# Two low-part tiles of a split fp32 product start at other offsets in SBUF

**Profiler page.** One profiled execution on the slowest core, in us unless ns is written; L12 is line 12 of the kernel. 1 busy time (PEld: TensorE's weight loads), 2 busy tenths in 40 slices (PEclk: granted clock), 3 DMA queues, 4 the chain that ended last, 5 costly groups with the idle time before them and its releaser, 6 DMA issues.

```text
span 2836.0 us, 48142 instructions
## 1 busy us (share of the span) xinstructions
PE 2564.6 (90%) x20220; PEld 2459.5 (87%) x20220; DVE 1680.8 (59%) x2562; ACT 1299.6 (46%) x1880; POOL 374.1 (13%) x190
## 2 busy tenths in 40 slices
PE   8999788987999999998889979999887899868998
PEld 8999677975999999997788859999875899856998
DVE  6656545566566666555555585666554676554774
ACT  5446432542444454465225434454433665434663
POOL 0013212420000000032223210000000241000430
PEclk9999888986999999998889989999996899987998
DMA  6665300630656666554005505566450465521553
GB/s 210 188 184 150 89 1 1 188 110 1 191 176 194 185 186 192 179 153 138 1 1 146 152 1 161 182 213 187 151 151 1 126 194 182 153 69 60 161 186 116
DMA packets 391477, 376.37 MB, mean 133 GB/s; under 512 B 24919, under 2 KB 390365, under 8 KB 391261
## 3 DMA queue, kind: packets, MB, share of 16 engines
q1 hardware_dynamic: 390128, 371.71, 43.5%
q10 hardware_dynamic: 1132, 1.58, 0.2%
HBM read 372.14 MB, written 1.06 MB: 132 GB/s over the span
## 4 chain that ended last, share of the span: by engine, by line
PE 81%; DVE 11%; ACT 6%; issue 2%; DMA 0%; DVEq 0%; ACTq 0%; SPq 0%
PE psum L659 22%; PE psum L660 21%; PE psum L661 21%; PE psum L1123 4%; PE psum L1114 3%; DVE w_lo L522 2%; ACT w_hi L513 1%; DVE psum L898 1%; PE psum L1128 1%; PE psum L2197 1%; PE psum L1586 1%; PE psum L2171 1%; PE psum L2176 1%; ACT scores L2210 1%; PE psum L1190 0%
## 5 line engine op out<-in xcount | busy, mean ns | idle before, releaser
L659 PE MATMUL psum<-x_hi,w_hi 128*128 128x256 f32 (+1 forms) x3936 | 1117.5, 284 | 64.9 <-DVE x_lo L727 27.3
L660 PE MATMUL psum<-x_lo,w_hi 128*128 128x256 f32 (+1 forms) x3936 | 1110.4, 282 | 0.0
L661 PE MATMUL psum<-x_hi,w_lo 128*128 128x256 f32 (+1 forms) x3936 | 1109.7, 282 | 0.0
L522 DVE TENSOR_TENSOR w_lo<-raw,w_hi 128x1024 fp32r<-128x1024 f32 (+1 forms) x602 | 717.6, 1200 | 645.1 <-ACT w_hi L513 643.1
L513 ACT CAST w_hi<-raw 128x1024 fp32r<-128x1024 f32 (+1 forms) x720 | 722.6, 1025 | 384.3 <-PE psum L661 361.5
L659 PEld LDWEIGHTS psum<-x_hi,w_hi 128*128 128x128 f32 (+1 forms) x3936 | 754.5, 192 | 74.5 <-issue 32.7
L661 PEld LDWEIGHTS psum<-x_hi,w_lo 128*128 128x128 f32 (+1 forms) x3936 | 754.0, 192 | 0.4
L660 PEld LDWEIGHTS psum<-x_lo,w_hi 128*128 128x128 f32 (+1 forms) x3936 | 750.0, 191 | 0.8
L522 POOL TENSOR_TENSOR w_lo<-raw,w_hi 128x1024 fp32r<-128x1024 f32 x118 | 289.9, 2457 | 1974.9 <-ACT w_hi L513 1974.9
L659 PE MATMUL psum<-hid_hi,w_hi 128*128 128x256 f32 x1056 | 296.0, 280 | 0.6 <-DVE hid_lo L2371 0.6
L660 PE MATMUL psum<-hid_lo,w_hi 128*128 128x256 f32 x1056 | 295.9, 280 | 0.0
(11 more groups left out here) (324 smaller groups left out, 3423.4 us busy)
## 6 DMA issues: line engine op xcount, KB each, us to landing
raw<-in_w_in SPq DMA_DIRECT2D x448, 256.0 KB, 3.1
raw<-in_ffn_w_in SPq DMA_DIRECT2D x352, 256.0 KB, 3.4
raw<-in_ffn_w_out SPq DMA_DIRECT2D x176, 256.0 KB, 3.3
raw<-in_w_up SPq DMA_DIRECT2D x176, 256.0 KB, 3.3
raw<-in_w_down SPq DMA_DIRECT2D x88, 256.0 KB, 3.1
raw<-in_ssm_w_branch SPq DMA_DIRECT2D x64, 256.0 KB, 3.2
raw<-in_dn_w_branch SPq DMA_DIRECT2D x32, 256.0 KB, 3.0
raw<-in_w_out SPq DMA_DIRECT2D x32, 256.0 KB, 3.1
```

The costliest lines, as they stand in the source:

```text
L522: eng.tensor_tensor(k.lo[b % RING][:, 0:n], k.raw[b % RING][:, 0:n], k.hi[b % RING][:, 0:n].bitcast(F32), ALU.subtract).then_inc(k.lo_made ...
L659: nc.tensor.matmul(out, wh, xh, start=start, stop=False, skip_group_check=True)
L660: nc.tensor.matmul(out, wh, xl, start=False, stop=False, skip_group_check=True)
L661: return nc.tensor.matmul(out, wl, xh, start=False, stop=stop, skip_group_check=True)
```

**Timings so far.**

| | before |
|---|---|
| median of 3 runs | 2839.62 us (2820.01 to 2842.86) |
| profiled execution, its own time | 2837.34 us |
| span of its records | 2836.0 us |
| PE busy | 2564.6 us (90%) |
| PEld busy | 2459.5 us (87%) |
| DVE busy | 1680.8 us (59%) |
| ACT busy | 1299.6 us (46%) |
| POOL busy | 374.1 us (13%) |
| mean granted TensorE clock | 0.922 |
| chain that ended last | PE 81%, DVE 11%, ACT 6%, issue 2% |
| of it L659, L660, L661 | 22%, 21%, 21% |

**Computes.**

```python
def swiglu(x, w_in, w_out):                       # D_MODEL 1024, D_FF 2816
    gate, up = jnp.split(x @ w_in, 2, axis=-1)
    return (jax.nn.silu(gate) * up) @ w_out

def first_block(x, ...):
    for l in range(DEPTH):                        # DEPTH 2
        h = h + 0.5 * swiglu(rms_norm(h, ffn1_norm[l]), ffn1_w_in[l], ffn1_w_out[l])
        u = rms_norm(h, mix_norm[l])
        (z_s, xbc, dt_s, qkv, z_d, b_d, a_d, gate_s, gate_d) = jnp.split(u @ w_in[l], ...)
        ...
        h = h + merged @ w_out[l]
        h = h + 0.5 * swiglu(rms_norm(h, ffn2_norm[l]), ffn2_w_in[l], ffn2_w_out[l])
    return rms_norm(h, final_norm)

def second_block(x, ...):
    for l in range(DEPTH):
        x = x + rms_norm_2(hybrid_mixer(rms_norm_2(x, ...), ...), ...)
        x = x + rms_norm_2(conv_ffn(rms_norm_2(x, ...), ...), ...)
    return x
```

**Modification.**

```diff
     k.h, k.tmp = m.put("h", [P, ND, S]), m.put("tmp", [P, ND, S])
-    k.xh, k.xl = m.put("x_hi", [P, ND, S], F32R, 192), m.put("x_lo", [P, ND, S], F32R, 192)
+    k.xh, k.xl = m.put("x_hi", [P, ND, S], F32R, 192), m.put("x_lo", [P, ND, S], F32R, 0)
     k.scale, k.ones = m.put("rs", [P, 2, S]), m.put("ones", [P, P])
...
-    k.hid_h, k.hid_l = m.put("hid_hi", [P, NF, S], F32R, 192), m.put("hid_lo", [P, NF, S], F32R, 192)
+    k.hid_h, k.hid_l = m.put("hid_hi", [P, NF, S], F32R, 192), m.put("hid_lo", [P, NF, S], F32R, 448)
     late = m.at
```

**Effect.** New time over old: 1.0109, so slower.

| | before | after |
|---|---|---|
| median of 5 runs | 2830.9 us (2814.54 to 2842.86) | 2860.85 us (2853.22 to 2869.03) |
| ratio, with 95% interval | | 1.0109 [1.0058, 1.0161] |
| profiled execution, its own time | 2837.34 us | 2853.22 us |
| span of its records | 2836.0 us | 2851.9 us |
| PE busy | 2564.6 us | 2582.4 us |

A forecast was written before the change was run, and what follows sets the result against it. The prediction took TensorE's matrix stream to bound the kernel. Its 4,960 products streaming x_lo or hid_lo, at 0 ns extra each, summed to 0 us, so it forecast 2,838 us, range 2,805 to 2,868.

The forecast's parts named there:

- TensorE's stream of split products bounds the kernel there: Where the change acts, TensorE's matrix stream was said to bound: PE 90% busy, 81% of the chain of waits.
- no instruction or wait changes: Across the kernel, the change was said to remove no instruction, transfer or wait, only to move x_lo and hid_lo.
- VectorE's making of x_lo: VectorE writes x_lo 80 times at 480 ns; a tenth more on all 80 was put at 4 us.
- hid_lo at 448 is harmless: Products streaming hid_lo, moved by 256 bytes: an offset of 448 was said to stream no differently, 0 ns each.
- the step that failed: In TensorE's products, moving operands on a whole KB and 192 bytes past it were said to take 118 ns alike.
- 4,960 x 0 ns: Sum over the 3,904 + 1,056 products that stream x_lo or hid_lo: no added time each, 0 us in all.
- The mis-sized term: The added time of all 4,960 TensorE products streaming x_lo or hid_lo, claimed to be 0 us.
- The stated way to the slower side: High part at 192 alternating with low part elsewhere costs each of 4,960 low products some 10 ns: 50 us, 2,888 us.
- the stated range: Whole kernel's time forecast between 2,805 and 2,868 us, around 2,838 us; runs before spread from 2,820 to 2,843.
- no measurable change: Whole kernel forecast to stay at 2,838 us; within 1% was given a chance of 0.68.
- slower by over 1%: Whole kernel's time rising by more than 1%, given a chance of 0.17.

**Why the prediction was wrong.**

The main cause of the slowdown: the change puts x_lo at the same offset within a KB as the weights that TensorE loads, and in the long streams a product whose moving tile shares the weights' offset takes 120 ns from start to start. The x stream (the products that stream x_hi or x_lo) had a quick pace of 113.4 ns in 156 of its 440 undisturbed blocks of 24 products before the change. After it no block has it, most run at 117.9 ns with each x_lo product at 120.0, and 135 blocks run at 119.3 ns. One product of 120.0 ns in three and two of 113.4 would give 115.6 ns (an estimate from these paces), so the quick pace is out of reach while x_lo shares the weights' offset. With x_lo alone moved the kernel took 2863.39 us, 1.0143 [1.0113, 1.0173] of the kernel before as timed beside it; with hid_lo alone, 1.0012 [0.9983, 1.0040]. With the weights moved to 192 bytes past a KB, where x lies, the x products took 120 ns each (2900.28 us); with x on KBs and the weights at 192 they took 117.8 ns, in few blocks 113.3 (2864.15 us).

- Right: that TensorE's stream of split products bounds the kernel there, that no instruction or wait changes, and that VectorE's making of x_lo does not matter. That took 480 ns before and after, with 27.3 us of TensorE's waits in both.
- Right: that hid_lo at 448 is harmless. Alone it moved nothing that can be measured.
- Wrong, the step that failed: "a moving operand on a whole KB, and one 192 bytes past it, stream equally fast", and so a sum of 4,960 x 0 ns. It rested on 18 products of x at 60 us and 9 of the latent tiles (the attention layers' narrower product, on whole KBs), both at 118 ns. First, one stretch of x was taken for all of it. The trace of before had x at 444 products in 50 us at 550 to 600 us, beside 427 at 60 to 110 us, so x at 192 had a quicker pace that the latent tiles had never shown. Second, the latent tiles were no control: their few products showed 118 ns before, 120 with both parts of x on KBs, and with the weights moved away once 113 and once 118, at offsets of their own that never changed. That they agreed with x at 118 ns was a coincidence and said nothing of x.
- The mis-sized term: in place of 0 us stand about 20 us in the profiled executions (1999.4 to 2019.7 us between starts), 16.5 of them from the lost quick pace by 156 x 24 x 4.42 ns. The medians differ by 30 us. How many blocks are quick differs from one execution to the next; with hid_lo alone moved it was 281, and losing these would cost 29.8 us by the same product (an estimate).
- The stated way to the slower side (a low part at another offset than the high part costs each low product 10 ns, 2,888 us) had the right sign and the wrong reason. With both parts of x on whole KBs, hence no difference between them, the kernel was slower still, 1.0212 [1.0189, 1.0236]. Its size was too large: it counted 1,056 products of hid_lo, which cost nothing, and two thirds of the blocks of x had the middle pace of 117.8 ns before. In the blocks that run near that pace after, an x_lo product does take 120.0 ns, but the two others of the triple take 117.1 and 116.3, and the mean stays at 117.9.
- The time landed inside the stated range, 2860.85 us in 2,805 to 2,868, but that range was as wide as it was because the runs before spread. The forecast was no measurable change, and the ratio is 1.0109 [1.0058, 1.0161]; slower by over 1% had been given a chance of 0.17.

The Trainium skill's page "TensorE: Matmul & The Clock Gate", section "Step-by-step: what each phase is for", says that TensorE has two independent read ports into SBUF, so that loading the next weights takes no read bandwidth from the running product. The runs here differ: the x products take 120.0 ns where weights and moving tile lie at equal offsets, and 113.3 or 117.8 ns where they don't. So the pace of loads and products together does depend on the two addresses, and the measurement decides; no view shows the ports themselves.

What stays open: why the same stream settles at the quick pace after some stalls and at the middle one after others. In executions with the same x, 156 and 281 blocks were quick, and no run was made to settle it. With x on KBs and the weights at 192 the 120 ns were gone and still only 17 blocks were quick, so that the quick pace returns once the offsets differ is not shown, and x_hi at 192 with x_lo on a KB and the weights at a third offset was not run. Where the 119.3 ns of the 135 blocks come from is open too. That the two reads meet in the memory is the plainest reading of the offsets, but no view shows the memory itself.

**What to carry to other kernels.**

Compare paces, not durations: count products in equal windows along the whole stream (427 against 444 in 50 us, at a mean duration that moved by 2 ns), before one stretch is taken for the rest. When a tile of SBUF is moved, look at which other operand the same engine reads at the same time; by itself neither 0 nor 192 past a KB brought the 120 ns here, sameness with the weights' offset did. And a control is one only if it differs from the case in nothing but the thing asked.

**What the runs showed of the hardware.**

- A stream of fp32r products of 128x128 by 128x256, each with its own weight load, starts one every 113.3 or 117.8 ns at the upper clock where x or the hidden rows lie off the weights' offset, and mostly stays at one of the two until a stall or a change of tiles. With moving tile and weights at the same offset it starts one every 120.0 ns, steadily (444 blocks of x and 130 of the hidden rows with the weights at 192 past a KB). At 2.4 GHz 120.0 ns are 288 cycles for 256 columns.
- In these streams it is the relation that counts: offsets 0 and 0 (moving tile and weights), and 192 and 192, both gave 120 ns; 192 and 0, and 0 and 192, gave 113.3 and 117.8, and so did hidden rows with the low part at 448 and the weights at 0. Weight slices that start 512 bytes farther on gave the same 120 ns, so the sameness that counts repeats within a KB; how fine it is was not measured.
- Twelve latent products in a row at offsets 0 and 0 took 118 ns each in the kernel before and 120 in the one with both x tiles on KBs, so a short stretch can run at another pace than the long streams.
- TensorE is shown as 100% busy at each of these paces, so the busy share does not tell them apart.
